# The last expert of a MoE layer kept out of DRAM, and the closing sums prepared between experts

## The diff under test

The last expert's rows are no longer scattered. Its scaled rows stay in SBUF (`y_last`), and a 0/1 matrix `token_hot` says which token each of them belongs to; TensorE multiplies the two into PSUM. The places of Y4 that its scatter would have filled get zeros, written by an indirect DMA before the last expert's work. Y4 is therefore complete when expert 31 of 32 has been scattered, and is read back into slots of `wide` as the last expert gives them free. x1 plus the biased gates times ga2 (`base`), the gain and the turned gates are made by eleven "chores", one behind each of eleven small experts that a small expert follows. At the end VectorE adds the rows of Y4 in pairs, TensorE adds the two sums to PSUM by products with the identity, and VectorE multiplies by ga2 and adds `base`. GpSimd takes no part in the sums.

```diff
@@ -64,6 +64,13 @@
         RANKS.append(_big)
         _big += 1
 SMALL = [r < N_SMALL for r in RANKS]
+
+
+CHORES = [("gates", 0, 0)] + [("gain", kind, hf) for kind in range(2) for hf in range(2)]
+CHORES += [("base", i, hf) for i in range(NT) for hf in range(2)]
+_quiet = [it for it in range(4, NE - 1) if SMALL[it] and SMALL[it + 1]]
+assert len(_quiet) >= len(CHORES) and SMALL[NE - 1]
+CHORE_AFTER = dict(zip(_quiet, CHORES))
 LIMIT, ALPHA = 7.0, 1.702
 EPS = 1e-6
 SCALE = HD ** -0.5
...
@@ -240,7 +247,10 @@
         XT = c3(carve(DT * P), P)
         HT = c3(carve(DT * P), P)
         MOE_END = cursor[0]
-        last_rows = carve(TOPK * D, last_at)
+        base = h2n
+        hT_rows = hT.rearrange("p a b -> p (a b)")
+        y_last, token_hot = hT_rows[:, 0:512], c3(hT_rows[:, 512:512 + NT * P], P)
+        zeros = hT_rows[:, 1024:1536]
 
 
         scur = [0]
...
@@ -470,10 +483,7 @@
 
 
         banks = [0, 1, 2, 3, 6, 7]
-        TURNS = [(0, "gates", 0, 0, NE)]
-        TURNS += [(banks[(n + 1) % 6], "x1", n // 2, n % 2, TILES[n // 2][1]) for n in range(6)]
-        TURNS += [(banks[(n + 7) % 6], "gate", n // 2, n % 2, (P, NSM)[n // 2]) for n in range(4)]
-        BIAS_BANKS = [4, 6, 0]
+        TAIL_BANKS = [0, 2, 6]
 
         def key_bank(tp):
 
...
@@ -547,17 +557,14 @@
             sp.nop()
 
             sp.wait_ge(back_in, 1)
-            for i in (2, 0, 1):
-                a, n = TILES[i]
-                dst = ring[0:n, 2 * i:2 * i + 2, :].rearrange("p s c -> p (s c)") if i < 2 else last_rows[0:n, :]
-                sp.dma_start(dst, Y4[TOPK * a:TOPK * (a + n), :].rearrange("(p k) n -> p (k n)", k=TOPK)
-                             ).then_inc(back[i], 16)
-            sp.wait_ge(y_ready, 1)
-            sp.dma_start(o["y_prompt"][0, 0:P, :], acc[:, 0, :]).then_inc(y_out, 16)
-            sp.wait_ge(y_small, 1)
-            sp.dma_start(o["y_sample"].rearrange("b t n -> (b t) n"), acc[0:NSM, 2, :]).then_inc(y_out, 16)
-            sp.wait_ge(y_ready, 2)
-            sp.dma_start(o["y_prompt"][0, P:NPR, :], acc[:, 1, :]).then_inc(y_out, 16)
+            for i, (a, n) in enumerate(TILES):
+                sp.wait_ge(chunks_used, (NE - 1) * EXP_CHUNKS + 2 * i + 2)
+                sp.dma_start(wide[0:n, 2 * i:2 * i + 2, :].rearrange("p s c -> p (s c)"),
+                             Y4[TOPK * a:TOPK * (a + n), :].rearrange("(p k) n -> p (k n)", k=TOPK)).then_inc(back[i], 16)
+            for i, (a, n) in enumerate(TILES):
+                sp.wait_ge(y_ready, i + 1)
+                dst = o["y_prompt"][0, a:a + n, :] if i < 2 else o["y_sample"].rearrange("b t n -> (b t) n")
+                sp.dma_start(dst, base[0:n, i, :]).then_inc(y_out, 16)
             sp.wait_ge(y_out, 16 * NT)
 
 
...
@@ -669,6 +676,7 @@
 
             pool.wait_ge(h2_out, 32)
             chain(pool.memset(XR, 0.0))
+            chain(pool.memset(zeros, 0.0))
             n_big = 0
             for it in range(-1, NE):
                 if it + 1 < NE:
@@ -676,7 +684,12 @@
                     if not SMALL[it + 1]:
                         biases(it + 1, n_big)
                         n_big += 1
-                if it >= 0:
+                if it + 1 == NE - 1:
+                    pool.indirect_dma_start(
+                        Y4.rearrange("t (h n) -> (t h) n", h=2),
+                        bass.IndirectOffsetOnAxis(ap=rows_of[:, (NE - 1) % 3, 0:1], axis=0), zeros, None,
+                        bounds_check=NTOK * TOPK * 2 - 1, oob_is_err=False).then_inc(zeroed, 16)
+                if 0 <= it < NE - 1:
                     store_rows(it, it % 3, SMALL[it])
             pool.wait_ge(ids_ready, 1)
             most = pool.value_load(cnt_i[0:1, 0:1], min_val=0, max_val=NTOK + CAP - HALF_CAP)
@@ -687,19 +700,13 @@
                         fetch_rows(it, 0, False)
                         biases(it, it - N_SMALL)
                         store_rows(it, 0, False)
-                        pool.wait_ge(scattered, (it + 1) * 16)
+                        pool.wait_ge(scattered, it * 16)
                 pool.nop()
             pool.nop()
-            pool.wait_ge(scattered, NE * 16)
+            pool.wait_ge(scattered, (NE - 1) * 16)
+            pool.wait_ge(zeroed, 16)
             pool.sem_inc(back_in, 1)
 
-            pool.wait_ge(acc_ready, 1)
-            pool.wait_ge(back[2], 16)
-            rows, m = c3(last_rows[0:NSM, :], D), NSM
-            chain(pool.tensor_tensor(rows[:, 0:2, :], rows[:, 0:2, :], rows[:, 2:4, :], ALU.add))
-            chain(pool.tensor_tensor(rows[:, 0, :], rows[:, 0, :], rows[:, 1, :], ALU.add))
-            chain(pool.tensor_tensor(rows[:, 0, :], rows[:, 0, :], ga2n[0:m, 1, :], ALU.mult))
-            pool.tensor_tensor(acc[0:m, 2, :], acc[0:m, 2, :], rows[:, 0, :], ALU.add).then_inc(y_small, 1)
             pool.wait_ge(out_rows, 16 * 6)
             pool.wait_ge(out_keys, 16 * 2)
 
...
@@ -993,10 +1000,14 @@
 
             def copy_result(it, at, small):
                 act.wait_ge(chunks_used, (it + 1) * EXP_CHUNKS)
-                if not isinstance(it, int) or it:
+                if not isinstance(it, int):
+                    act.wait_ge(scattered, (it - 1) * 16)
+                elif 0 < it < NE - 1:
                     act.wait_ge(scattered, it * 16)
                 act.wait_ge(info_ready, it + 1)
-                if small:
+                if isinstance(it, int) and it == NE - 1:
+                    act.activation(y_last, PS[:, 4, :], ACT.Copy, scale=gate_of[:, at:at + 1]).then_inc(y_scaled, 1)
+                elif small:
                     act.activation(yb[:, 0:512], PS[:, 4, :], ACT.Copy, scale=gate_of[:, at:at + 1]).then_inc(y_scaled, 1)
                 else:
                     act.activation(yb.rearrange("p (b c) -> p b c", b=2), PS[:, 4:6, :], ACT.Copy,
...
@@ -1013,6 +1024,16 @@
                 copy_hidden(it, 0, False)
                 sigmoid(it, 1)
                 copy_hidden(it, 1, False)
+
+            def act_chore(kind, i, hf):
+                if kind == "base":
+                    return
+                act.wait_ge(chore_fill, CHORES.index((kind, i, hf)) + 1)
+                if kind == "gates":
+                    act.activation(GT[:, :], PS[0:NE, 7, 0:NTOK], ACT.Copy).then_inc(chore_done, 1)
+                else:
+                    m = (P, NSM)[i]
+                    act.activation(ga2n[0:m, i, 512 * hf:512 * hf + 512], PS[0:m, 5, :], ACT.Copy).then_inc(chore_done, 1)
 
             act.sem_inc(y_scaled, 1)
             act.preload_act_table_set("sigmoid_and_others")
...
@@ -1397,10 +1413,13 @@
 
                 dve.wait_ge(info_fill, n + 1)
                 if not isinstance(n, int):
-                    dve.wait_ge(scattered, n * 16)
+                    dve.wait_ge(scattered, (n - 1) * 16)
                 elif n >= 3:
                     dve.wait_ge(scattered, (n - 2) * 16)
                 V.tensor_copy(gate_of[:, at:at + 1], PS[:, 3, 0:1])
+                if isinstance(n, int) and n == NE - 1:
+                    for i, (a, m) in enumerate(TILES):
+                        TS(token_at[:, i:i + 1], PS[:, 3, 2:3], OFF - a, None, ALU.add)
                 if small:
                     last = TS(rows_of[:, at, :], PS[:, 3, 1:3], 2.0, offs, ALU.mult, ALU.add)
                 else:
...
@@ -1445,6 +1464,18 @@
                     chain(TS(u1[:, part], PS[:, 1, part], LIMIT, -LIMIT, ALU.min, ALU.max))
                     STT(hb[:, part], u1[:, part], 1.0, g1[:, part], ALU.add, ALU.mult).then_inc(hb_ready, 1)
 
+            def dve_chore(kind, i, hf):
+                if kind != "base":
+                    return
+                n, m = CHORES.index((kind, i, hf)), TILES[i][1]
+                part = base[0:m, i, 512 * hf:512 * hf + 512]
+                dve.wait_ge(chore_fill, n + 1)
+                dve.wait_ge(chore_done, n)
+                dve.wait_ge(h2_out, 32)
+                chain(TT(part, PS[0:m, 7, :], ga2n[0:m, i // 2, 512 * hf:512 * hf + 512], ALU.mult))
+                chain(TT(part, PS[0:m, 5, :], part, ALU.add))
+                dve.sem_inc(chore_done, 1)
+
             place(RANKS[0], SMALL[0])
             gates()
             expert_gates()
...
@@ -1456,6 +1487,13 @@
                     info(it + 1, (it + 1) % 3, SMALL[it + 1])
                 if it + 2 < NE:
                     place(RANKS[it + 2], SMALL[it + 2])
+                if it - 1 in CHORE_AFTER:
+                    dve_chore(*CHORE_AFTER[it - 1])
+                if it + 1 == NE - 1:
+                    dve.wait_ge(info_ready, NE)
+                    for i, (a, m) in enumerate(TILES):
+                        last = TS(token_hot[:, i, :], iota, token_at[:, i:i + 1], None, ALU.is_equal)
+                    last.then_inc(hot_ready, 1)
                 if SMALL[it]:
                     small_dve(it)
                 else:
...
@@ -1479,21 +1517,18 @@
                 dve.nop()
             dve.nop()
 
-            dve.wait_ge(rt_copy, 6 + len(TURNS))
```

(105 more changed lines are left out.)

## The program it belongs to

```python
def moe_ffn(x, ...):                       # x: 288 tokens x 1024 (256 prompt, 32 sample)
    top_logit, top_e = lax.top_k(logits, 4)            # 4 of 32 experts for each token
    gate = jax.nn.softmax(top_logit, axis=-1)
    ...
    gu = xb @ w_gu[e] + b_gu[e]                        # 1024 -> 2048
    g = jnp.minimum(g, 7.0); u = jnp.clip(u, -7.0, 7.0)
    y = ((u + 1.0) * (g * sigmoid(1.702 * g))) @ w_down[e] + b_down[e]
    ...
    return segment_sum(y_rows * row_gate[:, None], row_tok)   # sum of a token's 4 rows

x = x + ga1 * merge_branches(...)          # called x1 below
ffn = moe_ffn(modulate(x, g_norm2, sh2, sc2), ...)
x = x + ga2 * ffn                          # the output y; ga2 depends on the sequence
```

## Baseline

| | |
|---|---|
| median time of three runs | 1720.54 us |
| the profiled execution's own time | 1720.64 us |
| its span | 1718.9 us |
| TensorE (PE) busy | 1498.8 us, 87% |
| VectorE (DVE) busy | 421.1 us, 24% |
| ScalarE (ACT) busy | 299.5 us, 17% |
| GpSimd (POOL) busy | 305.0 us, 18% |
| moved by DMA | 546.90 MB, mean 318 GB/s |

### Its profile

One profiled execution on the slowest core, in us unless ns is written; L12 is line 12 of the kernel. 1 busy time (PEld: TensorE's weight loads), 2 busy tenths in 40 slices (PEclk: granted clock), 3 DMA queues, 4 the chain that ended last, 5 costly groups with the idle time before them and its releaser, 6 DMA issues.

```text
span 1718.9 us, 18955 instructions
## 1 busy us (share of the span) xinstructions
PE 1498.8 (87%) x6863; PEld 733.5 (43%) x6863; DVE 421.1 (24%) x771; ACT 299.5 (17%) x498; POOL 305.0 (18%) x289
## 2 busy tenths in 40 slices
PE   5698976788999589999999999989989999989972
PEld 2356743353699444334334334334334334334321
DVE  2255244434122522111111111112101111111116
ACT  1222443334243201100100100101100100100001
POOL 1345522231275011010010010010010010010004
PEclk9898988898999689999999999999999999999996
DMA  9663766685744658899999999999999999999983
GB/s 322 247 254 133 285 238 250 213 317 196 262 155 147 251 182 298 314 397 379 392 396 393 392 391 394 389 385 397 388 390 394 388 392 394 392 386 389 395 308 143
DMA packets 225825, 546.90 MB, mean 318 GB/s; under 512 B 15503, under 2 KB 15583, under 8 KB 222338
## 3 DMA queue, kind: packets, MB, share of 16 engines
q1 hardware_dynamic: 207392, 496.93, 78.3%
q0 software_dynamic: 17440, 45.73, 7.3%
q10 hardware_dynamic: 898, 3.01, 0.5%
HBM read 542.19 MB, written 15.47 MB: 324 GB/s over the span
## 4 chain that ended last, share of the span: by engine, by line
PE 64%; SPq 12%; DMA 11%; DVE 7%; ACT 3%; issue 2%; POOL 0%; ACTq 0%; POOLq 0%; DVEq 0%
PE PS L1504 59%; SPq L520 10%; DMA wide<-in_w_gu 5%; PE PS L1671 3%; DMA ring<-in_w_in 2%; SPq L523 1%; PE PS L1834 1%; DVE arena L1446 1%; DVE arena L1445 1%; DMA ring<-choice_rows 1%; DMA arena<-in_x_sample 1%; PE PS L1647 0%; DVE arena L1173 0%; POOL WL L597 0%; DMA ring<-in_w_ada 0%
## 5 line engine op out<-in xcount | busy, mean ns | idle before, releaser
L1504 PE MATMUL PS<-wide,arena 128*64 128x512 f32 (+1 forms) x3072 | 902.8, 621 | 32.6 <-DMA wide<-in_w_gu 30.5
L1504 PEld LDWEIGHTS PS<-wide,arena 128*64 128x64 f32 (+1 forms) x3072 | 329.0, 157 | 570.9 <-issue 566.8
L665 POOL DMA_INDIRECT choice_rows<-arena,rows_of x32 | 32.6, 1020 | 777.6 <-ACT arena L1002 348.9
L597 POOL TENSOR_TENSOR WL<-ring,WL 128x1024 fp32r<-128x1024 f32 x48 | 117.7, 2461 | 147.9 <-ACT WL L742 147.8
L1504 PE MATMUL PS<-WH,WL 128*128 128x288 f32 x768 | 108.1, 303 | 13.1 <-issue 8.6
L1504 PEld LDWEIGHTS PS<-WH,WL 128*128 128x128 f32 x768 | 106.5, 195 | 17.0 <-issue 10.4
L742 ACT ACTIVATE WL<-ring 128x1024 fp32r<-128x1024 f32 x56 | 58.2, 1056 | 161.5 <-DMA ring<-in_w_in 93.0
L1504 PE MATMUL PS<-WL,WH 128*128 128x512 f32 (+1 forms) x288 | 69.9, 402 | 16.5 <-DVE WH L1106 10.1
L1671 PE MATMUL PS<-cst,ring 128*128 128x128 f32 x512 | 67.3, 289 | 17.6 <-ACT arena L834 6.9
L1671 PEld LDWEIGHTS PS<-cst,ring 128*128 128x128 f32 x512 | 60.0, 148 | 38.3 <-issue 32.3
L1438 DVE TENSOR_SCALAR arena<-PS 128x512 f32<-128x512 f32 x23 | 15.9, 691 | 244.3 <-PE PS L1504 244.3
(11 more groups left out here) (268 smaller groups left out, 1120.7 us busy)
## 6 DMA issues: line engine op xcount, KB each, us to landing
wide<-in_w_gu SPq DMA_DIRECT2D x256, 1024.0 KB, 14.9
wide<-in_w_down SPq DMA_DIRECT2D x128, 1024.0 KB, 15.3
ring<-in_w_ada SPq DMA_DIRECT2D x24, 1024.0 KB, 7.1
ring<-in_w_in SPq DMA_DIRECT2D x20, 1024.0 KB, 7.7
ring<-in_cache_sb_k SPq DMA_DIRECT2D x32, 256.0 KB, 4.4
ring<-in_cache_sb_k POOLq DMA_DIRECT2D x32, 256.0 KB, 5.1
ring<-in_cache_sb_v SPq DMA_DIRECT2D x32, 256.0 KB, 3.6
ring<-in_cache_sb_v POOLq DMA_DIRECT2D x32, 256.0 KB, 4.4
```

The source lines that it names most:

```text
L597: pool.tensor_tensor(low, raw_half(h), high.bitcast(F32), ALU.subtract).then_inc(mix_low, 1)
L665: pool.indirect_dma_start(Y4.rearrange("t (h n) -> (t h) n", h=n), bass.IndirectOffsetOnAxis(ap=rows_of[:, at, 0:1], axis=0), yb[:, 0:D // ...
L1504: return T.matmul(out, lhsT, rhs, start=start, stop=stop, skip_group_check=True)
```

## On the chip

Run time went down by 1.0%.

| | before | after |
|---|---|---|
| median, us | 1721.88 (1716.4 to 1724.1, 6 runs) | 1702.78 (1699.82 to 1709.13, 6 runs) |
| ratio | 1 | 0.9896, 95% interval 0.9875 to 0.9918 |
| span of the profiled execution, us | 1718.9 | 1702.0 |
| last expert's result copy (ScalarE) starts, us | 1675.63 | 1679.28 |
| from there to the end of the span ("the tail"), us | 43.3 | 22.7 |

The change is 19.1 us faster by the medians, and the profiled executions differ by 16.9. The tail is 20.6 us shorter, and the copy that begins it comes 3.65 us later.

What follows compares the result with a forecast made beforehand. Weight DMA and TensorE nearly level, then a serial tail. Copy at 1676.3, products until about 1691.5, multiply and add 2.4, store 2 to 3: end near 1697, 22 us earlier; 2 us charged for preparations. Predicted 1700 us, range 1692 to 1711.

Steps and rivals of the forecast that it cites:

- The rows land near 1680, behind weights that are through at about 1667: Read-back beside the last expert: DMA engines nearly idle from about 1667, so 4.6 MB queued behind the weights lands near 1680.
- The pair sums hide beside the products: Final sums: VectorE's pair sums, twice the 1.22 us of 1,024 columns, hide beside TensorE's identity products.
- The products' cost: Tail on TensorE: 0.86 to 1.0 us each, about 4 us for six 0/1 products, 11 for twelve identity products.
- The preparations cost 2 us between the experts: Expert stage: eleven preparations, about 18 us of TensorE, fall partly into its 25.1 us of weight waits; 2 us charged.
- The rival, that TensorE is the real limit there and the time ends at 1727 us: Between experts: preparations delay weight requests and a slow clock eats the rest, giving 1727 us; chance of slower 0.04.
- The clock: Tail on TensorE: stays busy, unlike the 0.58 granted before after gaps; a fall during identity products would add 5 to 8 us.

## Review

### Why the prediction was right, and which of its terms were off

**Main cause.** The change is faster (1702.78 us against 1721.88) because the work between the last expert's result and the end fell from 43.3 to 22.7 us. Kernels that carry the change out in steps show what each step is worth there:

| kernel | tail, us | step | median by the kernel before |
|---|---|---|---|
| before | 43.3 | | 1 |
| only the preparations moved between the experts | 41.5 | -1.8 | 1.0013 |
| and the sums on TensorE and VectorE, none on GpSimd | 33.2 | -8.3 | 0.9961 |
| and the last expert added by the 0/1 product, read-back still late | 28.2 | -5.0 | 0.9909 |
| and the read-back beside the last expert (the change) | 22.7 | -5.5 | 0.9896 |

The tail is the time from the start of the last expert's result copy to the end of the span, in one profiled execution of each kernel. So half of the shorter tail, 10.5 us, is the scatter and the read-back taken off it, and two fifths, 8.3 us, is the way of summing (this step also reads the small tile back last instead of first). By the medians the last two steps come out at about 9 and 2 us instead of 5.0 and 5.5: their sum is firm, the split between them is not. The 1.8 us of the first step are a scatter that took 3.17 us instead of 4.86, and not a gain of the moved preparations.

**The steps need each other.** Moved alone, the preparations gained nothing (ratio 1.0013, interval 0.9994 to 1.0033), since before the change VectorE had finished them at 1691.1 us and the rows landed at 1693.4. Yet with all the rest changed and the preparations put back behind the last expert, the kernel took 1721.31 us, all of the gain gone: what had hidden them was the scatter and the read-back that the change takes off the tail. Part of that loss may come from the order in which that kernel does it: its 0/1 products start only when the last preparation is done, 19.6 us after the result copy began, and ran at a lower clock. A part's worth depends on what else stands beside it.

**Direction and size: right.** Predicted were 1700 us in a range of 1692 to 1711; measured 1702.78. The new tail was added up from its own links: from the end of the result copy to the end 20.7 us were forecast (1676.3 to 1697), and 22.0 measured. But the prediction explained the gain by the scatter and the read-back alone, and these are half of it; the sum of the time came out even so, since it was made of the new links' own durations and did not need the reason why the old sums were slow.

**"The rows land near 1680, behind weights that are through at about 1667": wrong, by up to 8 us.** They landed at 1682.6, 1687.5 and about 1688.7. The prediction read the end of the weights off the DMA engines' mean share, 0.40 in the stretch from 1665 to 1670 us. But the last weight chunk of the kernel before was asked for at 1656.6, and such a chunk lands 14.0 us or more after that, so not before 1670.6. In the kernel after, the last one was asked for at 1660.2 and landed no sooner than 14.9 us later, at 1675.1, with the rows queued behind it. The view of the line that issues these four chunks, kernel before, 1640 to 1719 us:

```profile
L523 SPq DMA_DIRECT2D wide<-in_w_down x4: 902/1132/3059, 1651.0 to 1656.6; - x4
...
DMA to landing us min/median/max: 14.0/15.1/15.9
```

After the change the share was 0.04 from 1685 to 1690 us, and in that stretch the second tile landed, at 1687.5: a mean share near nothing still hid a transfer that had not landed. The Trainium skill, DMA: Bandwidth & Descriptors, section "Why a DMA increments its semaphore by 16 and not by 1", says that up to 16 engines finish a transfer independently and that only the full count means that all has landed; the trace agrees, with 16 GB/s moving from 1685 to 1690 us while VectorE still waited for rows.

**"The pair sums hide beside the products": half right.** TensorE waited 1.84 us of the first one's 2.29, because it was done with the 0/1 products at 1683.1, when the rows had landed for half a microsecond. A gap of 1.28 us came ahead of the second tile's products, behind its late landing and its pair sum. The third was hidden.

**The products' cost: nearly right.** Twelve identity products were put at 11 us and took 10.95; six 0/1 products were put at 4 us and took 2.97. The end of the products was put at 1691.5 and came at 1697.2: the last result came 3.65 us later, the two waits for pair sums took 1.84 and 1.28, and the 0/1 products gave 1.0 back. So rows that landed up to 8 us later than thought cost only 3.1 us, since TensorE had other products to do meanwhile.

**"The preparations cost 2 us between the experts": not contradicted.** From the first expert's result to the last one's it took 1017.5, 1020.2 and 1020.2 us in three kernels without them there, and 1018.9 to 1021.8 us in five with them: less than 1 us apart in the mean, where kernels of one kind differ by up to 2.9. The rival, that TensorE is the real limit there and the time ends at 1727 us, falls. The preparations, put at about 18 us of TensorE, show 13.5 us of products and transposes in the trace. Between 750 and 1650 us TensorE waited 25.1, 31.9 and 23.3 us for weights in the three kernels without them, and 14.1 to 22.2 in the five with them: 7.7 less in the mean, so more than half of that work went into waits that were there. Of the 3.65 us by which the last result came later, 1.5 were there at the first expert's result, ahead of all preparations.

**The clock: right.** TensorE was granted 1.00 through all the products of the tail, where it stayed busy. In the kernel with the preparations put back, where it had been busy for 2.77 us of the 5 before, it was granted 0.50, and the same 0/1 products took 5.36 us instead of 2.97.

**What the prediction did not see: GpSimd.** It took the time of the old sums as given. With the third tile's sums taken from GpSimd and given to VectorE, and nothing else changed but the order of the stores, the kernel before took 1715.55 us against 1720.77 (ratio 0.9970, interval 0.9952 to 0.9989), and its tail 37.1 us instead of 43.3, though VectorE had three tiles to do instead of two. Beside GpSimd, VectorE's operations of 1,024 columns took 5.40, 3.24 and 3.24 us and its pair add 4.20; alone they take 1.2 and 2.3. Each slow one ended about its plain time after GpSimd's operation. The Trainium skill, SBUF — State Buffer, section "SBUF: two separate sides", says that a VectorE operation with two SBUF inputs and a GpSimd operation that reads SBUF take turns on one port pair, each holding it for the whole instruction; the trace agrees: VectorE's first add began 20 ns ahead of GpSimd's and took its plain 2.29 us, and the next one waited until GpSimd's 6.61 us were over. Of the 6.2 us, 4.2 are shorter sums on VectorE (18.2 us instead of 22.4) and 2.1 their earlier start, with the rows of the small tile. By this, leaving GpSimd out is about half of the 8.3 us that the new sums gained; that is an estimate, as no kernel that reads the rows late had all its sums on VectorE with the preparations moved. The identity products themselves are worth about 5 us once the rows are read early: with the same sums on VectorE alone the kernel took 1705.96 us, its tail 28.4 us instead of 22.7, about 1 us of it by a later landing.

Left open: why the second tile landed some 5 us after the DMA engines' mean share had fallen (0.86 from 1680 to 1682 us, 0.26 in the next two, landing at 1687.5). No run isolated that.

### What to carry to other kernels

Price a serial tail by its links, and ask of each hidden piece what hides it: preparations that cost nothing under a scatter and a read-back of 16 us cost 18 us where they were put back with those gone, so move both or neither. Before splitting element-wise sums between VectorE and GpSimd, look at the duration of VectorE's adds while GpSimd runs; here handing over one tile of three took some 6 us from VectorE and made the rest 10 us slower (22.4 us for two tiles, where 6.1 us a tile are enough). Read when a transfer ends from its time to landing, not from the mean DMA share.

### What the runs showed of the hardware

- An add or multiply of 128x1024 float32 from two SBUF tiles took 1.22 us on VectorE alone, and 3.24 or 5.40 us beside GpSimd operations of only 32 partitions; GpSimd's took 3.20 us for 32x1024 beside VectorE, where VectorE alone took 1.21.
- The 4.6 MB read with no weights in flight had its first 2 MB landed after 7.8 us and the last 0.5 MB after 14.6; asked for behind queued weights, 19.3 and 24.2 us.
- Products of 512 columns in pairs that use different halves of the partitions took 0.5 us each (2.97 us for six); over all 128 partitions four took 3.70 us, 0.92 each, at the same granted clock of 1.00.
